# Pooling stage: block differences of the normalised columns made on GpSimd instead of VectorE

### What is the reference?

```python
def multiscale_pool_mix(h, w_pool, b_pool, pool_scale):
    ...
    pooled = jnp.stack(means, axis=2).astype(h.dtype) - hg
    y = jnp.einsum('blgc,gce->blge', pooled, w_pool) + b_pool
    return y.reshape(B, L, D_MODEL) * pool_scale

def conv_ffn(h, w_up, conv_w, conv_b, w_down):
    u = h @ w_up
    ...

def second_block(...):
    for i in range(DEPTH):
        ...
        x = x + gate_m * rmsnorm_2(y, g_post_mix[i])
        ...
        h = modulate(rmsnorm_2(x, g_pre_ffn[i]), shift_f, scale_f)
        x = x + gate_f * rmsnorm_2(conv_ffn(h, w_up[i], ...), g_post_ffn[i])
```

### Which lines change?

The 12 subtractions `combined` of the first three pairs (128x512 each) and the two of `combined_low` of the first pair (128x1024 each) go from VectorE to GpSimd. There they stand between the powers: the first two differences of pairs 0 and 1 behind the second power of tiles 3 and 5, the other two behind the first power of tiles 4 and 6, the low parts of pair 0 around the second power of tile 5, and all four differences of pair 2 behind the last power. The second pair's low parts stay on VectorE at tile 6, and all of the last pair's work stays there too.

```diff
         for i in range(TILES):
             self.power(pool, i, self.rs_mix, core.mixed_mean, core.mixed_rstd)
+            if i in (4, 6):
+                self.combine(pool, i // 2 - 2, 2)
+                self.combine(pool, i // 2 - 2, 3)
+            if i == 5:
+                self.combine_low(pool, 0, 0)
             self.power(pool, i, self.rs_n, core.n_mean, core.n_rstd)
+            if i == 5:
+                self.combine_low(pool, 0, 1)
+            if i in (3, 5):
+                self.combine(pool, i // 2 - 1, 0)
+                self.combine(pool, i // 2 - 1, 1)
+            if i == TILES - 1:
+                for n in range(4):
+                    self.combine(pool, PAIRS - 2, n)
...
+    def combine(self, eng, j, n):
+        core = self.core
+        b11, b21, b12, b22 = self.own(j)
+        if n == 0:
+            eng.wait_ge(core.n_low.sem, core.n_low.at(2 * j + 2))
+        out, a, b = ((b11, b12, b11), (b12, b22, b12), (b22, b22, b11), (b21, b22, b21))[n]
+        eng.wait_ge(core.combined.sem, core.combined.at(4 * j + n))
+        eng.nop(nofuse=True)
+        eng.tensor_tensor(out, a, b, ALU.subtract).then_inc(core.combined.sem, 1)
+
+    def combine_low(self, eng, j, part):
+        core = self.core
+        a, done = ((5, core.combined_low_dve), (3, core.combined_low))[part]
+        eng.wait_ge(core.combined_high.sem, core.combined_high.at(2 * j + part + 1))
+        eng.wait_ge(done.sem, done.at(j))
+        eng.nop(nofuse=True)
+        eng.tensor_tensor(self.combined.quarters(j, 1, a, a + 2), self.whole(j)[:, (a - 3) * QUARTER:(a - 1) * QUARTER],
+                          self.combined.quarters(j, 0, a, a + 2).bitcast(F32), ALU.subtract).then_inc(done.sem, 1)
...
                     self.ahead.first_low_dve(dve, 0)
                     core.enter(self.mark)
-                else:
-                    combined(i // 2 - 1, 0)
-                    combined(i // 2 - 1, 1)
                 continue
...
             if i <= 2:
                 self.rows_low(dve, EARLY + 2 + i // 2)
-            else:
-                combined_low(i // 2 - 2)
+            elif i == TILES - 2:
+                for part in range(2):
+                    self.combine_low(dve, 1, part)
...
         low(TILES - 2)
         normed_columns(TILES - 1)
-        combined_low(PAIRS - 2, (0,))
+        self.combine_low(dve, PAIRS - 2, 0)
         low(TILES - 1)
-        combined(PAIRS - 1, 0)
-        combined(PAIRS - 1, 1)
-        combined_low(PAIRS - 2, (1,))
-        combined_low(PAIRS - 1)
+        for n in range(4):
+            self.combine(dve, PAIRS - 1, n)
+        self.combine_low(dve, PAIRS - 2, 1)
+        for part in range(2):
+            self.combine_low(dve, PAIRS - 1, part)
```

More of the change, by code:

```diff
@@ L4176, in low @@
             dve.tensor_tensor(dst, src, high.bitcast(F32), ALU.subtract).then_inc(core.n_low.sem, 1)
[L4178 to L4192, removed]
         weigh_sums(EARLY)
```

### What did one profiled run look like?

One profiled execution on the slowest core, in us unless ns is written; L12 is line 12 of the kernel. 1 busy time (PEld: TensorE's weight loads), 2 busy tenths in 40 slices (PEclk: granted clock), 3 DMA queues, 4 the chain that ended last, 5 costly groups with the idle time before them and its releaser, 6 DMA issues. The chain is left out here.

```text
span 3414.5 us, 57689 instructions
## 1 busy us (share of the span) xinstructions
PE 3312.4 (97%) x18405; PEld 2922.4 (86%) x18405; DVE 2154.1 (63%) x4449; ACT 1738.1 (51%) x4102; POOL 1401.6 (41%) x1778
## 2 busy tenths in 40 slices
PE   8999999999999999999999989999999889999999
PEld 7999788999999997788999878888787778888787
DVE  7567673555777776547887676665347776665335
ACT  3678216668777772325666553333335643333333
POOL 6465544555666765313333434443002234443000
PEclk9999999999999999999999999999999899999999
DMA  8211772111212126300000322222464122222464
GB/s 305 69 32 46 279 262 102 45 37 54 64 55 69 57 64 235 140 1 26 0 0 18 118 75 86 80 86 86 136 218 158 50 74 86 80 86 86 137 202 160
DMA packets 111990, 338.32 MB, mean 99 GB/s; under 512 B 11794, under 2 KB 40386, under 8 KB 102979
## 3 DMA queue, kind: packets, MB, share of 16 engines
q1 hardware_dynamic: 111810, 336.12, 28.4%
HBM read 274.18 MB, written 61.10 MB: 98 GB/s over the span
## 5 line engine op out<-in xcount | busy, mean ns | idle before, releaser
L2145 PE MATMUL ps<-down_high,hidden_high 128*128 128x512 f32 x688 | 269.2, 391 | 7.4 <-DVE hidden_low L2012 4.5
L2147 PE MATMUL ps<-down_high,hidden_low 128*128 128x512 f32 x688 | 268.0, 390 | 0.0
L2146 PE MATMUL ps<-down_low,hidden_high 128*128 128x512 f32 x688 | 268.0, 389 | 0.0
L2010 DVE TENSOR_TENSOR down_low<-down_raw,down_high 128x1024 fp32r<-128x1024 f32 x86 | 108.7, 1264 | 247.7 <-ACT down_high L1923 247.3
L2081 PE MATMUL ps<-columns_combined,up_high_even 128*128 128x512 f32 (+1 forms) x648 | 248.2, 383 | 12.5 <-DVE columns_combined L4191 2.7
L2082 PE MATMUL ps<-columns_combined,up_high_even 128*128 128x512 f32 (+1 forms) x648 | 246.9, 381 | 0.0
L2083 PE MATMUL ps<-columns_combined,up_low_even 128*128 128x512 f32 (+1 forms) x648 | 246.8, 381 | 0.0
L2081 PE MATMUL ps<-columns_combined,up_high_odd 128*128 128x512 f32 x616 | 239.9, 389 | 4.6 <-DVE gates L2018 4.6
L2083 PE MATMUL ps<-columns_combined,up_low_odd 128*128 128x512 f32 x616 | 239.7, 389 | 0.0
L2082 PE MATMUL ps<-columns_combined,up_high_odd 128*128 128x512 f32 x616 | 239.7, 389 | 0.0
L1923 ACT ACTIVATE down_high<-down_raw 128x1024 fp32r<-128x1024 f32 x86 | 91.2, 1060 | 284.3 <-PE ps L2147 271.7
(11 more groups left out here) (469 smaller groups left out, 10107.9 us busy)
## 6 DMA issues: line engine op xcount, KB each, us to landing
mod_weights<-in_w_mod SPq DMA_DIRECT2D x48, 1024.0 KB, 6.5
up_raw<-in_w_up SPq DMA_DIRECT2D x44, 1024.0 KB, 4.9
down_raw<-in_w_down SPq DMA_DIRECT2D x88, 512.0 KB, 3.6
hidden_columns<-hidden SPq DMA_DIRECT2D x44, 512.0 KB, 2.6
hidden_columns<-hidden_columns SPq DMA_DIRECT2D x88, 256.0 KB, 3.9
w_unit_raw<-in_w_in_b SPq DMA_DIRECT2D x22, 768.0 KB, 4.4
x_kept<-x SPq DMA_DIRECT2D x24, 512.0 KB, 3.1
group_rows<-unit_rows SPq DMA_DIRECT2D x64, 132.0 KB, 1.8
```

The lines of the kernel that those rows point to most:

```text
L2145: nc.tensor.matmul(out, h_hi[to][:, t], down_hi[to][:, cols], start=begin, stop=False)
L2146: nc.tensor.matmul(out, h_hi[to][:, t], down_lo[to][:, cols], start=False, stop=False)
L2147: last = nc.tensor.matmul(out, h_lo[to][:, t], down_hi[to][:, cols], start=False, stop=(end and to == self.slot(h, f, s)))
```

### How fast was the old version?

| | us |
|---|---|
| median of 3 runs | 3415.88 (3415.35 to 3422.26) |
| the profiled execution's own time | 3416.32 |
| its span in the profile | 3414.5 |
| PE busy in the span | 3312.4 (97%) |
| DVE busy | 2154.1 (63%) |
| ACT busy | 1738.1 (51%) |
| POOL busy | 1401.6 (41%) |

### Did it help?

The kernel needs nearly the same time, 0.21% more.

| | kernel before | changed kernel |
|---|---|---|
| median of 18 runs | 3417.61 us | 3425.53 us |
| lowest and highest | 3413.48, 3426.15 | 3420.0, 3434.25 |
| the profiled execution | 3416.32 us, span 3414.5 | 3425.86 us, span 3424.1 |

The ratio is 1.0021, with a 95% interval of 1.0014 to 1.0027: slower by 7.2 us (4.8 to 9.2, that is the ratio's distance from 1 times 3417.61).

The account below looks back on a forecast made before the run. TensorE was taken as 97% busy overall, waiting on VectorE and ScalarE in the pooling stage, with only a few of 3416 us movable. -1.7 + 2.7 = +1.0 us gave 3417.0 us, range 3413.5 to 3421.0.

Parts of the forecast that it names:

- the sum: Pooling stage: -1.7 us early and +2.7 us at the end, together +1.0 us, so no change that counts.
- The early gain of 1.7 us: Early pooling stage: VectorE's shorter list gains about 1 us from differences and about 0.7 us from low parts.
- the rival: Moved operations: VectorE and GpSimd hold each other up, 1 us for each of 14, giving 3430 us; chance of slower 0.05.
- The end term: Pooling stage's end: third pair's four differences behind GpSimd's last power take about 5.2 us, adding 2.7 us.

### Why was the prediction wrong?

The changed kernel is slower by 7.2 us (4.8 to 9.2), and the main cause is the third pair's four differences: on GpSimd they can only start behind its last power, take 6.33 us there instead of 2.87, and keep ScalarE idle for 4.25 us ahead of the last tile's columns, which stand behind them in ScalarE's order. With these four alone moved to GpSimd and nothing else, the kernel took 1.0018 (1.0009 to 1.0027) times the time of the kernel before, +6.2 us; with these four alone put back on VectorE in the changed kernel it took 1.0006 (0.9998 to 1.0015), +2.1 us.

The prediction was 3417.0 us, no change that counts, as a sum of two terms: -1.7 us early in the stage, from VectorE's shorter list, and +2.7 at its end, from the third pair's four differences behind GpSimd's last power. Its mechanism at the end was right and named this very queue, but both terms were off in the same direction and a third was missing. From a common start (VectorE's `weigh_mixed` of tile 2, ahead of all that the change moves), ScalarE's first high part of the third pair came 4.79 us later than before, not the 0.95 us that the sum came to ahead of rounding.

- **The early gain of 1.7 us was the step that failed most.** The shorter list on VectorE did let its multiplications (`weigh_mixed`) start earlier, by about as much as the sum said: that of tile 4 by 0.9 us (18.52 instead of 19.42 us from the common start, where the sum had about 1), that of tile 5 by 1.6 (27.37 instead of 29.00). But each was followed by the addition of the same tile (`add_mixed`), which took 2.06 and 3.15 us instead of 1.28 while GpSimd worked on one of the moved operations; a third one, for tile 6, took 2.05 with no gain ahead of it. With the third pair's four differences alone moved, every `add_mixed` took 1.28 or 1.29 us, so it is the early operations that prolong them. The three prolongations, 0.78, 1.87 and 0.77 us, ate the gain and left tile 6 later by 0.92. That the two engines hold each other up had been named, as the strongest way to a slower time, and priced at 1 us for each of 14 operations; but it was given to the rival and left out of the sum, where three of them belonged. Which three could be read from the order: behind GpSimd's first power of tiles 4, 5 and 6 stands a moved operation, and `add_mixed` of that tile waits for the same power, so GpSimd began its operation 0.3 us ahead of the addition all three times. The operations behind the second powers met no `add_mixed`; one of them prolonged a low part of VectorE from 0.69 to 2.77 us, by which tile 6 fell no further behind (0.25 us late at the end of tile 5's addition, 0.15 at the start of tile 6's multiplication). No run put the three elsewhere, so whether the early gain would then have reached the stage's end is not shown.
- **The end term was sized at 2.7 us and measured 3.87** (4.79 less 0.92). Four subtractions were put at 5.2 us from half of GpSimd's 2.39 us for 128x1024. Three took 1.28 or 1.29 us, about as said, and one 2.09, while VectorE subtracted; with the gaps the four took 6.33, and they began 0.57 us late, since VectorE's low part of tile 5 was the last thing they waited for. With all 14 operations left on GpSimd but the last tile pulled forward in ScalarE's order, the last pair's differences started 3.4 us earlier than in the changed kernel, so what hurts is the engine that waits in order and not only GpSimd's speed. The time shows this less clearly: that kernel took 1.0009 (1.0001 to 1.0018) times the time of the kernel before, which overlaps the changed kernel's interval.
- **A term was missing: TensorE's clock.** Between the first and the third step of the feed-forward (taken at ScalarE's second pass over `hidden`) the difference grows from 4.99 to 6.46 us. In that stretch TensorE waits 3.42 us for VectorE instead of 2.35 and then runs at a lower granted clock. Windows of 10 us at the same distance from the common start; the columns are the window, its length, busy us and instructions of PE, PEld, DVE, ACT and POOL, then the granted clock, DMA share and GB/s. The kernel before first:

```profile
2774.36:2784.36 10.00, 8.77 (x39) 7.27 (x40) 4.29 (x6) 4.28 (x4) 5.87 (x2) 1.00 0.10 14
```

The changed kernel:

```profile
2777.35:2787.35 10.00, 6.58 (x23) 5.00 (x22) 5.75 (x6) 3.98 (x4) 5.43 (x2) 0.86 0.13 52
```

Behind the wait the 128x512 matmuls of the kernel before take 0.47 us once and then 0.39 or 0.40; those of the changed one 0.47, 0.40, 0.39, 0.39, then 0.59 and seven times 0.63, as the two timelines show, the kernel before first:

```profile
2775.59 0.47 PE L2081 MATMUL ps<-columns_combined,up_high_odd 128*128 128x512 f32 x1 [2.35 <-DVE gates L2018]
```

```profile
2783.45 0.47 PE L2081 MATMUL ps<-columns_combined,up_high_odd 128*128 128x512 f32 x1 [3.42 <-DVE gates L2018]
...
2784.22 0.39 PE L2081 MATMUL ps<-columns_combined,up_high_odd 128*128 128x512 f32 x1
...
2785.26 0.63 PE L2081 MATMUL ps<-columns_combined,up_high_odd 128*128 128x512 f32 x1
```

These eight slow matmuls start 0.42 us apart instead of 0.23, 1.6 us in all, and the granted clock from 2784.40 to 2787.90 us was 0.51, the lower of its two levels. The growth was 1.47 us here, 1.64 with the third pair put back on VectorE, 2.54 with it alone moved, and 1.29 with ScalarE's order changed. The kernel before has a stretch at the lower level too, at the stage's end (its 128x256 matmuls took 0.41 us, at a granted clock of 0.50 from 2750.90 to 2754.10 us), where the changed kernel's took 0.28. So TensorE restarted there 5.0 us later than before, as VectorE did, but began its next group of products (those with `up_high_odd`) only 3.8 us later, and then had the longer wait for VectorE.

So the predicted 0.95 us becomes 6.46 in the trace: 2.62 from the early gain that turned into a loss, 1.22 from the end term, 0.20 between ScalarE's high part and the first feed-forward step, and 1.47 from the clock. In the 0.20 us the new helper has its share: the last pair's differences and the low parts with them, on VectorE as before but issued behind a separate waiting instruction, took 3.08 and 3.67 us instead of 2.87 and 3.56. The measured 7.2 us holds 6.46 within its interval.

What stays open is the price of the ten early operations alone. With the third pair put back on VectorE about 2 us remained, with an interval that includes 0. In that kernel's one trace the third feed-forward step came 3.85 us later than before, of which 0.89 stood at tile 6's addition, 0.67 came from the third pair's four differences themselves (3.08 us, from 0.50 us after the part that they wait for, against 2.87 from 0.04) and 1.64 from the clock. Whether the early operations would set off the clock's fall without the helper's cost, no run shows.

### What carries over to other kernels?

Work moved to an idle engine is priced at the place where it is queued: what it stands behind there, what the consumer's engine has behind the wait in its own order, and the slower engine's time, above all at the end of a stage, where no slack is left. Where two engines were seen to prolong each other's operations, put the prolongation of every operation that will overlap and lies on the path into the sum, and not into the tail; here it cancelled the whole gain of a shorter list. An operation queued right behind one that the other engine's next operation waits for will overlap that operation; here it did so three times out of three. A wait of a few microseconds on TensorE can cost more than its own length: here the lower granted clock behind it added 1.3 to 2.5 us.

### What did the runs show of the hardware?

VectorE's `add_mixed` (two inputs in SBUF, 128x1024) took 1.28 us alone and 2.05 to 3.15 us beside a GpSimd subtraction, and GpSimd's third difference 2.09 instead of 1.28 beside a VectorE subtraction. Operations of VectorE with an input in PSUM were not touched: `pooled_low` took 1.23 us from 2702.86 on, all of it inside GpSimd's two subtractions of together 2.71 us from 2702.46 on. The Trainium skill, page "SBUF — State Buffer", section "Who interferes with whom", says that a VectorE instruction with two SBUF inputs contends with a GpSimd instruction that reads SBUF, that the port pair which they share is an exclusive lock, and that one with at most one SBUF input, outside the modes that use both ports, doesn't contend; the trace agrees, with 3.15 against 1.23 us.

The clock's fall doesn't follow the length of the wait alone. With the third pair put back on VectorE TensorE waited only 2.27 us ahead of the same matmuls, less than the 2.35 of the kernel before, and still the first eight matmuls behind it took 0.62 or 0.63 us, and the granted clock of that kernel's window of 10 us (columns as above) was 0.83:

```profile
2780.19 0.62 PE L2081 MATMUL ps<-columns_combined,up_high_odd 128*128 128x512 f32 x1 [2.27 <-DVE gates L2018]
```

```profile
2776.72:2786.72 10.00, 7.73 (x28) 5.89 (x27) 3.98 (x4) 3.03 (x3) 7.07 (x3) 0.83 0.00 0
```

What decides it here is left open.
